# Short products contracted over 16 or 8 rows instead of zero-padded 128

**Trace summary.** The page is one execution under the profiler, slowest core; times in us unless marked ns, Lnnn a source line. Parts: engine busy times, 40 slices in busy tenths (PEclk is TensorE's granted clock), DMA queues, the critical chain, the costliest instruction groups (busy, mean ns, idle before and its releaser), DMA issues.

```text
span 4598.1 us, 60725 instructions
## 1 busy us (share of the span) xinstructions
PE 4376.9 (95%) x25140; PEld 2905.2 (63%) x25140; DVE 1410.3 (31%) x3446; ACT 867.1 (19%) x2217; POOL 329.4 (7%) x274
## 2 busy tenths in 40 slices
PE   7899999989999899999998999899999999999999
PEld 3676774434444477766443444587887788788888
DVE  2665661120000556653111000322222422312232
ACT  3223221010000222222001000222222202222220
POOL 0122210000000012120000000000110000011000
PEclk8999999999999899999999999999999999999999
DMA  3001002212222101011221222111111121111111
GB/s 109 29 29 41 29 17 82 87 55 74 76 75 69 55 28 34 26 40 54 87 82 51 75 76 77 51 51 51 56 51 51 51 68 56 51 56 56 51 56 65
DMA packets 71343, 261.61 MB, mean 57 GB/s; under 512 B 7920, under 2 KB 7920, under 8 KB 70816
## 3 DMA queue, kind: packets, MB, share of 16 engines
q1 hardware_dynamic: 69168, 250.62, 16.3%
q10 hardware_dynamic: 1904, 7.11, 0.5%
HBM read 253.51 MB, written 4.19 MB: 56 GB/s over the span
## 4 chain that ended last, share of the span: by engine, by line
PE 91%; DVE 4%; ACT 3%; DVEq 1%; issue 1%; DMA 0%; ACTq 0%; SPq 0%
PE ps L2246 27%; PE ps L1421 25%; PE ps L2366 10%; PE ps L2332 4%; PE ps L1590 3%; PE ps L1440 2%; PE ps L1524 2%; PE ps L2276 2%; PE ps L825 2%; PE ps L832 1%; PE ps L791 1%; PE ps L2257 1%; PE ps L817 1%; PE ps L2267 1%; PE ps L1543 1%; DVEq L1231 1%
## 5 line engine op out<-in xcount | busy, mean ns | idle before, releaser
L2246 PE MATMUL ps<-xT,ring 128*128 128x512 f32 x2656 | 1173.4, 601 | 58.0 <-ACTq L673 47.1
L2246 PEld LDWEIGHTS ps<-xT,ring 128*128 128x128 f32 x2656 | 507.3, 193 | 708.0 <-issue 708.0
L1421 PE MATMUL ps<-xT,ring 128*128 128x264 f32 (+2 forms) x3392 | 790.2, 389 | 17.4 <-DVE arena L1910 10.1
L1421 PEld LDWEIGHTS ps<-xT,ring 128*128 128x128 f32 (+1 forms) x3392 | 636.6, 191 | 134.3 <-DVE arena L1910 13.5
L2366 PE MATMUL ps<-arena,ring 128*128 128x512 f32 x1024 | 440.4, 592 | 2.4 <-ACT arena L2481 1.4
L2366 PEld LDWEIGHTS ps<-arena,ring 128*128 128x128 f32 x1024 | 194.2, 190 | 248.6 <-issue 248.6
L1421 PE MATMUL ps<-arena,ring 128*128 128x264 f32 (+1 forms) x1408 | 321.3, 386 | 2.3 <-DVEq L1811 2.3
L1421 PEld LDWEIGHTS ps<-arena,ring 128*128 128x128 f32 x1408 | 266.6, 191 | 46.7 <-issue 6.1
L1680 ACT ACTIVATE arena<-ps 128x264 f32<-128x264 f32 (+8 forms) x316 | 122.5, 388 | 677.6 <-PE ps L1421 588.9
L1054 ACT ACTIVATE arena<-ps 128x128 f32<-128x128 f32 (+1 forms) x268 | 103.0, 405 | 395.1 <-PE ps L2246 158.5
L2602 DVE TENSOR_TENSOR arena<-arena 128x512 f32<-128x512 f32 x64 | 44.3, 692 | 420.0 <-ACT arena L2481 420.0
(11 more groups left out here) (325 smaller groups left out, 5192.7 us busy)
## 6 DMA issues: line engine op xcount, KB each, us to landing
ring<-in_weights SPq DMA_DIRECT2D x467, 512.0 KB, 3.4
arena<-skew_dram ACTq DMA_DIRECT2D x8, 448.0 KB, 3.2
arena<-in_x SPq DMA_DIRECT2D x1, 2048.0 KB, 10.8
out_rows<-arena SPq DMA_DIRECT2D x8, 256.0 KB, 2.9
skew_dram<-arena ACTq DMA_DIRECT2D x4, 511.5 KB, 5.6
consts<-in_const SPq DMA_DIRECT2D x1, 1384.0 KB, 6.2
consts<-in_const ACTq DMA_DIRECT2D x1, 1252.0 KB, 5.5
arena<-in_buckets SPq DMA_DIRECT2D x1, 127.9 KB, 10.8
```

The costliest lines, as they stand in the source:

```text
L1421: mm = pe.matmul(o[0:m, 0:cols.stop - cols.start], ws[:, k, 0:m], src[:, k, cols], start=k == 0, stop=k == nk - 1)
L2246: m = pe.matmul(o, w[:, k, :], src[:, k, 0:S], start=k == 0, stop=k == KD - 1)
```

**Old kernel.**

| | before |
|---|---|
| median of 3 runs | 4599.89 us (4599.69 to 4606.4) |
| the profiled execution's own time | 4599.89 us |
| its span | 4598.1 us |
| mean granted TensorE clock | 0.972 |
| PE busy | 4376.9 us (95%), 25140 instructions |
| PEld busy | 2905.2 us (63%) |
| DVE busy | 1410.3 us (31%) |
| ACT busy | 867.1 us (19%) |
| POOL busy | 329.4 us (7%) |
| chain that ended last | PE 91%, DVE 4%, ACT 3% |

**Task.**

```python
h = jnp.concatenate([pad, meta, x], axis=1)          # N_META = 16
for l in range(DEPTH):                               # DEPTH = 2
    h = hybrid_layer(h, ...)
...
s = jnp.einsum('bqhd,bkhd->bhqk', qi, k).astype(jnp.float32) * scale
if log_cum is not None:                              # branch A
    s = s + (ci[..., :, None] - ck[..., None, :])
s = jnp.where(mask, s, NEG)
p = jax.nn.softmax(s, axis=-1)
return jnp.einsum('bhqk,bkhd->bqhd', p.astype(v.dtype), v)
```

**Change tried.** The product of the meta keys with their values is contracted over the 16 rows that hold data, and that of the forget bias over 8 rows. The memsets of the padding, the step `meta_zero` and ScalarE's wait for it are taken out.

```diff
@@ step declarations
-        step("meta_zero")
@@ half, TensorE
                 elif kind == "nc":
                     pe.wait_ge(*at("negc", L))
                     h = hf // 2
-                    mm = pe.matmul(o[:, 0:HALF], sel[:, 2 * u[1] + h, :], negc[:, k_cols(hf % 2)], start=True, stop=True)
+                    mm = pe.matmul(o[:, 0:HALF], sel[0:8, 2 * u[1] + h, :], negc[0:8, k_cols(hf % 2)], start=True, stop=True)
@@ values, TensorE
                     if meta:
-                        todo.append((ptm[:, h, 0:nq], v[:, 0, cv:cv + 64]))
+                        todo.append((ptm[0:META, h, 0:nq], v[0:META, 0, cv:cv + 64]))
@@ half, ScalarE
                 elif kind in ("v", "vc"):
                     dst = v2[:, u[1] % 2, :, :] if kind == "v" else vc
-                    act.wait_ge(*at("meta_zero", L))
                     open_()
@@ stack2_dve, start of the block
             dve.sem_inc(w_free[0], 1)
-            for z in (sel, ptm, vc[:, 0, :], vb[:, 0, :], negc, v2[:, :, 0, :]):
-                dve.memset(z, 0.0)
-            dve.drain().then_inc(STEPS["meta_zero"][0], 1)
             dve.tensor_copy(sel[0:8, :, :], ident[0:8, 0:8].rearrange("p (n o) -> p n o", o=1).broadcast_to([8, 8, P]))
@@ stack2_dve, end of a layer
                 fill("tail", L)
-                if L < LAYERS - 1:
-                    dve.memset(v2[:, :, 0, :], 0.0)
-                    did("meta_zero")
```

**After the run.** New time over old: 1.011, so slower.

The changed kernel took 4652.38 us (median of 4 runs, 4648.24 to 4656.23), the kernel before 4600.03 us (4599.69 to 4606.4). The ratio is 1.011, with a 95% interval of 1.0093 to 1.0128: 52 us slower.

The account below looks back on a forecast made before the run. TensorE was taken to bound the second block, so added time lands at the end. About 165 excursions at 0.14 to 0.24 us add 23 to 40 us, middle 32, giving 4632 us, range 4599 to 4652.

Parts of the forecast that it names:

- nothing is saved by a shorter contraction: Matmuls cut from 128 rows to 16 or 8: time follows the columns streamed, which stay, so no time saved.
- the memsets are worth nothing: Memsets at the seam of the two blocks and at the layer's end: off TensorE's path, counted 0 for both.
- going to 16 rows and back costs: TensorE's array going from 128 rows to 16 and back: claimed to cost 0.14 to 0.24 us each time.
- The price: Cost of one excursion on TensorE from 128 rows to 16 and back: 0.14 to 0.24 us.
- 0.14 from one transpose of a 16-row tile: Transpose of a 16-row query tile: 0.36 us pass where two plain steps would be 0.22, so 0.14 us lost.
- 0.10 from the dense products behind logits over 64 rows: Sixteen dense instructions after a 64-row matmul: 3.83 us against 3.73 behind a 128-row transpose, first weight load not hidden.
- The sample that the prediction chose: A 64-row matmul with sixteen dense instructions behind it, set against a 128-row transpose: 0.10 us more.
- The count: Excursions in the tile steps: 72 change twice, 12 once, together 156; forget bias adds 8 or more, about 165.
- the sum: Total cost of all excursions on TensorE: 23 to 40 us, in the middle 32.

**Why the prediction had the direction right and the size too small.**

**The main cause.** The forecast was 4632 us, with a range of 4599 to 4652; measured were 4652.38. The change makes the kernel 52 us slower by two costs on TensorE. The larger is the change of the array's rows between products that follow each other: 0.61 us in each of 72 steps, 44 us. It was shown by three runs that differ in the meta products. With 96 rows instead of 128 the kernel took 4603.14 us beside 4605.03 before, no difference; with 64 rows 4641.93 us, and the traced steps are as long as with 16; with 16 rows but the short products of both heads next to each other, so that a step goes to 16 rows and back once instead of twice, 4637.55 us, and a step lost 0.33 us instead of 0.61. The smaller is the clock: the forget bias over 8 rows alone took 4611.83 us, 7 us more, and TensorE's granted clock fell to 1.2 GHz behind seven of its eight units, where it fell behind two before. 44 and 7 us are 51, beside 52 measured.

**That nothing is saved by a shorter contraction** held. The 16-row weight load takes 0.18 us where the full one takes 0.19, and a unit of the forget bias (eight instructions) 2.37 us for 2.39. The Trainium skill, "TensorE: Matmul & The Clock Gate", section "LDWEIGHTS (loading the stationary operand)", says that a load's time depends on the columns and not on the rows; these loads agree, at 0.18 and 0.19 us.

**That the memsets are worth nothing** held by the traces. Where the second block begins, TensorE waits 0.27 us for ScalarE's squares with them and without them, and VectorE's seven instructions fewer were 1.5 us of its busy time. No run put all the memsets back alone.

**That going to 16 rows and back costs** held, and was the right mechanism. The runs with meta products over 64 and over 96 rows show where it begins: 64 rows pay, 96 don't. The Trainium skill, "TensorEngine Tiling (Array Packing)", section "Tiling Modes", lists tiles of 128, 64 and 32 rows and says that a change of the tiling mode drains TensorE; the runs fit that, with 0.00 us more in a step at 96 rows and 0.61 us at 64 and at 16, though what they show is the later start and not a drain as such. That the next weights are then not loaded ahead is read from the trace (a load begun 0.20 us after the last short product's start, where loads overlap before).

**The price was the step that failed.** The prediction put an excursion, from 128 rows to 16 and back, at 0.14 to 0.24 us: 0.14 from one transpose of a 16-row tile, and 0.10 from the dense products behind logits over 64 rows. Measured it is 0.61 us in a step with two, 0.31 each. The 0.10 us was rightly taken for a cost of the change of rows. The kernel before shows this in its timeline of PE, in logits of 272 columns over 64 and over 96 rows, each with the sixteen dense instructions behind them:

```profile
3170.64 0.73 PE L1524 MATMUL ps<-arena 64*128 64x272 f32 x4
3171.30 3.83 PE L1421 MATMUL ps<-xT,ring 128*128 128x264 f32 x16
...
3300.34 1.18 PE L1524 MATMUL ps<-arena 96*128 96x272 f32 x4
3301.36 3.73 PE L1421 MATMUL ps<-xT,ring 128*128 128x264 f32 x16
```

Dense instructions are late by 0.10 us behind 64 rows and not behind 96 (the 64-row logits also start two at a time, 0.01 us apart, so the pair isn't alike in all else), which could be read before any run. The sample that the prediction chose, logits of 16 columns, couldn't tell it: behind 96-row logits of 16 columns the dense ones take 3.83 us, too (at 3336.59). Nor was 0.14 us a price by itself, since the sixteen dense instructions behind that transpose also take 3.83 us (at 3524.68): the whole excursion of the transpose is 0.24 us, the upper end. The values cost still more for their count of instructions. The transpose is one instruction; a head's product is two, and in each short group and each full group the second one, too, is late, 0.16 us after the first where 0.11 is plain. With 0.09 us ahead of either group this makes 0.28 us for the second head of a step, and 0.33 for the first, whose first two instructions started 0.06 us apart before. The values' own group, in which full products start 0.11 us apart with loads of 0.19 us in flight, had no sample in the prediction.

**The count was nearly right.** Of about 165 excursions 144 pay. The 72 steps with two excursions pay as counted. The 12 steps with the 16-row query tile, counted with one each, pay nothing: the four instructions of the first took 0.33 us before (3009.49 to 3009.82) and 0.32 after (3015.88 to 3016.20). And the bias units, counted as eight excursions or more, lose nothing in their own products: the eight instructions of one took 2.39 us before, with two gaps of 0.42 us between starts where 0.22 is plain, at which TensorE waited for ScalarE to empty PSUM, and take 2.37 us over 8 rows. At the forecast's middle price of about 0.19 us the 21 counted too many are 4 us, which by luck hid a little of what the price lacked.

**The clock was not in the sum.** The prediction held TensorE's time to follow from starts and waits. Behind products over 8 of 128 rows the granted clock fell from 2.4 to 1.2 GHz although TensorE was busy 18 to 20 of 20 us behind them, and 17.5 to 20 before. Dense products then took 0.44 us from start to start instead of 0.22. In the trace of the kernel with only the 8-row bias they hold 9.6 us more than before, and its runs put the loss at 4 to 12 us. It isn't one execution's accident: the three traces with an 8-row bias have a fall within 20 us of the start of seven, six and four of the eight units, the three with a 128-row bias of two, two and one; and the mean granted clock was 0.967 to 0.970 in the ten executions with the 8-row bias alone, 0.970 to 0.971 in the nineteen of the kernel before beside them. That the clock falls there, and not with 64-row meta products, is shown. What about the 8-row products makes it fall isn't shown: a unit lasts as long as before, and the two memsets that were left out with the change had ended by 2945 us in the kernel before, ahead of all the units.

**Open.** The kernel with 64-row meta products lost 37 us by its medians while its traced steps add up to 43.7 us. The granted clock accounts for about as much as is missing: its four executions had 0.972 to 0.974 on average, the nineteen of the kernel before 0.970 to 0.971. The span times the share not granted, as an estimate of what the clock costs, is about 126 us for the first and 135 us for the second, 9 us apart. Why the clock stood higher there, and where in the kernel, isn't shown. The kernel before took 4600.03 us beside the changed one and 4605.03 us beside the other kernels, so sums across the two sets of runs are good to about 5 us.

**What to carry to other kernels.**

Zero padding up to the full contraction can be the cheaper form: the short products here saved nothing (a load of 0.18 us instead of 0.19), and between full products they cost the overlap of the next weight load, on the way in and on the way back, 0.31 us together. Before cutting rows look at what stands ahead and behind in TensorE's order: 96 rows among 128 cost nothing, 64 and 16 did, and where the short products of a step were put next to each other 0.28 of its 0.61 us was given back (in an order that made the values wrong here, with both sums open in one PSUM bank). A cost per change of form should be taken from a sample with the same columns, the same count of loads and the same neighbours, and a pair of rows that differ in little but the form, as the logits over 64 and over 96 rows do, tells where the cost begins.

**What the runs showed of the hardware that was not expected.**

The granted clock fell to 1.2 GHz behind short runs of 8-row products in a stream that kept TensorE as busy as before: 47.8 us at that level between 2990 and 4550 us of the span, against 17.1 us in the kernel before. A contraction over 64 rows and one over 16 cost the same to 0.01 us in a step, and one over 96 rows took what 128 take, 0.93 us for the eight instructions.
